# FFN of a hybrid decoder on eight cores: two gate/up tiles of the next group placed ahead of each down projection, the last tile ended by halves

**Profile.** The page is one execution under the profiler, slowest core; times in us unless marked ns, Lnnn a source line. Parts: engine busy times, 40 slices in busy tenths (PEclk is TensorE's granted clock), DMA queues, the critical chain, the costliest instruction groups (busy, mean ns, idle before and its releaser), DMA issues.

```text
span 1045.5 us, 18643 instructions; the slowest of 8 cores (1025.6 to 1045.5 us)
## 1 busy us (share of the span) xinstructions
PE 868.5 (83%) x6752; PEld 488.5 (47%) x6752; DVE 542.2 (52%) x865; ACT 477.9 (46%) x828; POOL 106.9 (10%) x158
## 2 busy tenths in 40 slices
PE   0156477898987979885789899999999999999986
PEld 0145365665655555552434344444444444444474
DVE  6976878988877878887223312331133212321131
ACT  4546357767575756645433721542135321411131
POOL 7502211111111101100004000000000000000000
PEclk9998599999988989896889999999999999999999
DMA  8864363653726363467724923300231003100220
GB/s 263 173 163 97 122 126 73 133 139 60 171 56 144 80 132 69 101 170 247 237 106 99 213 37 121 121 1 1 75 107 61 1 1 121 61 1 1 81 81 22
DMA packets 43196, 106.40 MB, mean 102 GB/s; under 512 B 5057, under 2 KB 18514, under 8 KB 41954
## 3 DMA queue, kind: packets, MB, share of 16 engines
q1 hardware_dynamic: 28994, 85.28, 25.2%
q0 software_dynamic: 14112, 19.93, 14.2%
HBM read 102.42 MB, written 34.23 MB: 131 GB/s over the span
## 4 chain that ended last, share of the span: by engine, by line
PE 62%; DVE 17%; ACT 9%; issue 7%; DMA 4%; DVEq 0%; ACTq 0%; SPq 0%
PE bankA L901 13%; PE bankV L901 13%; PE pairW L954 8%; PE pairO L954 7%; PE bankA L646 5%; DMA x1r<-x_scratch 3%; PE pairO L888 2%; PE bankA L659 2%; PE bankV L646 2%; DVE tp L1556 2%; DVE X L1569 1%; DVE X L1560 1%; PE pairW L868 1%; PE pairW L888 1%; PE pairW L858 1%
## 5 line engine op out<-in xcount | busy, mean ns | idle before, releaser
L1650 DVE TENSOR_TENSOR actT<-sgt,bankV 128x512 bf16<-128x512 f32 (+1 forms) x110 | 66.2, 607 | 219.8 <-PE bankV L901 177.7
L1231 ACT ACTIVATE sgt<-bankA 128x512 f32<-128x512 f32 (+1 forms) x110 | 57.6, 533 | 168.3 <-PE bankA L901 155.3
L901 PE MATMUL bankA<-h2T,wgA 128*128 128x512 bf16 (+1 forms) x440 | 92.2, 354 | 6.9 <-ACT sgt L1231 6.9
L901 PE MATMUL bankA<-h2T,wgB 128*128 128x512 bf16 (+1 forms) x440 | 90.6, 349 | 3.6 <-ACT sgt L1231 3.6
L901 PE MATMUL bankV<-h2T,wuA 128*128 128x512 bf16 (+1 forms) x440 | 91.8, 353 | 0.8 <-DVE actT L1650 0.8
L901 PE MATMUL bankV<-h2T,wuB 128*128 128x512 bf16 (+1 forms) x440 | 90.8, 350 | 0.0
L646 PE MATMUL bankA<-hT,win 128*128 128x256 bf16 (+3 forms) x648 | 81.3, 286 | 9.1 <-ACT vb L1043 6.8
L646 PEld LDWEIGHTS bankA<-hT,win 128*128 128x128 bf16 (+1 forms) x648 | 64.0, 105 | 21.3 <-issue 11.2
L901 PEld LDWEIGHTS bankA<-h2T,wgA 128*128 128x128 bf16 x440 | 40.4, 100 | 49.0 <-issue 9.7
L901 PEld LDWEIGHTS bankV<-h2T,wuA 128*128 128x128 bf16 x440 | 40.8, 100 | 43.6 <-issue 2.9
L901 PEld LDWEIGHTS bankV<-h2T,wuB 128*128 128x128 bf16 x440 | 40.1, 99 | 42.5 <-issue 1.8
(11 more groups left out here) (295 smaller groups left out, 1544.6 us busy)
## 6 DMA issues: line engine op xcount, KB each, us to landing
x_scratch<-xf SPq DMA_DIRECT2D x17, 512.0 KB, 3.7
x1r<-x_scratch SPq DMA_DIRECT2D x17, 512.0 KB, 5.5
x1o<-x_scratch SPq DMA_DIRECT2D x17, 512.0 KB, 4.4
wst<-w_in SPq DMA_DIRECT2D x8, 1032.0 KB, 8.9
xt<-xp SPq DMA_DIRECT2D x16, 512.0 KB, 6.2
xf<-xp SPq DMA_DIRECT2D x16, 512.0 KB, 11.3
yp<-ot SPq DMA_DIRECT2D x16, 512.0 KB, 2.9
wg_bf<-w_gate POOLq DMA_DIRECT2D x32, 176.0 KB, 4.4
```

Source lines behind the costliest of these rows:

```text
L901: ins = mm(bk[:, 0:ng], lhsT=wt[half][:, kt, c0:c0 + 128], rhs=h2T[:, kt, 0:ng], start=kt == 0, stop=kt == 7)
L1231: actv(sgt[ff % 2][:, 0:ng], bank("a", "gate", gi, ff)[:, 0:ng], AF.Silu).then_inc(*T.up("act_ffn", ("free", "gate", gi, ff), ("sgt", gi, ...
L1650: tt(actT[:, ff, 0:ng], sgt[ff % 2][:, 0:ng], bank("v", "up", gi, ff)[:, 0:ng], ALU.mult).then_inc(*T.up("dve_ffn", ("free", "up", gi, ff) ...
```

**Starting point.**

- time, median of 3 runs: 1043.59 us (1042.94 to 1044.5)
- span of the profiled execution, slowest core (core 4): 1045.5 us
- spans of the eight cores: 1025.6 to 1045.5 us
- PE busy over the span: 868.5 us, 83%
- DVE, ACT busy over the span: 542.2 us, 477.9 us (52%, 46%)
- share of PE in the chain that ended last: 62%
- mean granted TensorE clock, core 4: 0.939 of full speed

**Computes.**

```python
    x = x + rms_norm(mix, g_post_mix)

    h = rms_norm(x, g_pre_ffn)
    f = (jax.nn.silu(h @ w_gate) * (h @ w_up)) @ w_down
    x = x + rms_norm(f, g_post_ffn)
```

**Change tried.** Before the down projections of a group, PE makes the gate and up tiles 0 and 1 of the next group; ACT takes their SiLU there, and DVE their products behind the third down projection's output, since they overwrite actT, which the down projections read. Every group but the first then starts its own loop at tile 2. The second pair of `fnorm` moves one tile later, and in group 0 the first pair one tile earlier. The output norm of tile 15, the last of group 3, moves behind all gate/up tiles of group 4. The last tile, 16, is normed, multiplied and stored in two halves of 512 columns.

```diff
--- before.py
+++ after.py
@@ -263,6 +263,9 @@
     groups = [(g * GT, GT, yp, g * GT) for g in range(SEQ // GT)] + [(SEQ, 128, ys, 0)]
     gfirst = [0, 4, 8, 12, 16]
     TFF = NFF // 2
+
+    AHEAD = 2
+    LASTO = 16
 
     def nextgroup(gi):
         return list(range(gfirst[gi + 1], min(gfirst[gi + 1] + 4, 17))) if gi + 1 < len(groups) else []
@@ -576,6 +579,13 @@
                 o = gfirst[gi] + j
                 s.dma_start(out=x1o, in_=x1d[row0 + j * 128:row0 + (j + 1) * 128, :]).then_inc(
                     *T.up("dma_x1o", ("x1o", o), by=16))
+                if o == LASTO:
+                    for half in range(2):
+                        c = slice(512 * half, 512 * half + 512)
+                        s.wait_ge(*T.at("Oh", half))
+                        s.dma_start(out=ydst[yrow0 + j * 128:yrow0 + (j + 1) * 128, c], in_=ot[:, c]).then_inc(
+                            *T.up("dma_y", ("y_out", o), by=16))
+                    continue
                 s.wait_ge(*T.at("O", o))
                 s.dma_start(out=ydst[yrow0 + j * 128:yrow0 + (j + 1) * 128, :], in_=ot).then_inc(
                     *T.up("dma_y", ("y_out", o), by=16))
@@ -938,11 +948,14 @@
         for gi, (row0, ng, ydst, yrow0) in enumerate(groups):
             nt = ng // 128
             nxt = nextgroup(gi)
-            p.wait_ge(*T.at("h2T", gfirst[gi] + nt - 1))
-            for ff in range(TFF if gi == 0 else 0, NFF):
+            for ff in range(TFF if gi == 0 else AHEAD, NFF):
                 gate_up(gi, ff)
                 if nxt and ff in spots(gi):
                     ffn_tr(nxt.pop(0))
+            if gi + 1 < len(groups):
+                p.wait_ge(*T.at("h2T", gfirst[gi + 1] + groups[gi + 1][1] // 128 - 1))
+                for ff in range(AHEAD):
+                    gate_up(gi + 1, ff)
             if gi == 0:
                 p.wait_ge(*T.at("wd"))
             p.wait_ge(*T.at("actT", gi, NFF - 1))
@@ -953,6 +966,8 @@
                     for ff in range(NFF):
                         ins = mm(W[:, half * 512:(half + 1) * 512], lhsT=actT[:, ff, j * 128:(j + 1) * 128],
                                  rhs=wds[ff // 11][:, ff % 11, half * 512:(half + 1) * 512], start=ff == 0, stop=ff == NFF - 1)
+                    if o == LASTO and half == 0:
+                        full(ins, "downh", o)
                 full(ins, "down", o)
 
 
@@ -1261,6 +1276,27 @@
             a.copy(h2Ts[(n // 4) % 2][:, :, (n % 4) * 128:(n % 4 + 1) * 128], bank("w", "ftr", n).rearrange("p (q t) -> p q t", q=8)).then_inc(
                 *T.up("act_ffn", ("free", "ftr", n), ("h2T", n)))
 
+        def onorm(o):
+            s_ = fst2[o % 2]
+            a.wait_ge(*T.at("full", "down", o))
+            if o >= 1:
+                a.wait_ge(*T.at("y_out", o - 1))
+            seq("act_ffn", actv(ot, bank("o" if o % 2 else "w", "down", o), AF.Square, accum_out=s_[:, 0:1]))
+            seq("act_ffn", actv(s_[:, 1:2], s_[:, 0:1], AF.Ln, bias=eps_t, scale=1.0 / D))
+            actv(s_[:, 2:3], s_[:, 1:2], AF.Exp, scale=-0.5).then_inc(*T.up("act_ffn", ("ors", o)))
+
+        def lastnorm():
+            s_ = fst2[LASTO % 2]
+            a.wait_ge(*T.at("full", "downh", LASTO))
+            W = bank("w", "down", LASTO)
+            a.wait_ge(*T.at("actT", len(groups) - 1, NFF - 1))
+            seq("act_ffn", actv(sgt[0], W[:, 0:512], AF.Square, accum_out=s_[:, 0:1]), ("dsq", 0))
+            seq("act_ffn", actv(s_[:, 1:2], s_[:, 0:1], AF.Identity, bias=eps_t, scale=1.0 / D))
+            a.wait_ge(*T.at("full", "down", LASTO))
+            seq("act_ffn", actv(sgt[1], W[:, 512:1024], AF.Square, accum_out=s_[:, 3:4]), ("dsq", 1))
+            seq("act_ffn", actv(s_[:, 0:1], s_[:, 3:4], AF.Ln, bias=s_[:, 1:2], scale=1.0 / D))
+            actv(s_[:, 2:3], s_[:, 0:1], AF.Exp, scale=-0.5).then_inc(*T.up("act_ffn", ("ors", LASTO)))
+
         a.wait_ge(*T.at("x1_out", 16))
         a.wait_ge(*T.at("x1_out", 15))
         a.wait_ge(*T.at("states_out"))
@@ -1269,26 +1305,25 @@
         for gi, (row0, ng, ydst, yrow0) in enumerate(groups):
             nt = ng // 128
             nxt, sp_ = nextgroup(gi), spots(gi)
-            for ff in range(TFF if gi == 0 else 0, NFF):
+            for ff in range(TFF if gi == 0 else AHEAD, NFF):
                 gate_silu(gi, ff)
-                if ff == (12 if gi == 0 else 2):
+                if ff == (TFF if gi == 0 else 2):
                     for n in nxt[:2]:
                         fnorm(n)
-                if ff in sp_:
-                    k = sp_.index(ff)
-                    if k < len(nxt):
-                        fevac(nxt[k])
-                    if k + 2 < len(nxt):
-                        fnorm(nxt[k + 2])
-            for j in range(nt):
-                o = gfirst[gi] + j
-                s_ = fst2[o % 2]
-                a.wait_ge(*T.at("full", "down", o))
-                if o >= 1:
-                    a.wait_ge(*T.at("y_out", o - 1))
-                seq("act_ffn", actv(ot, bank("o" if o % 2 else "w", "down", o), AF.Square, accum_out=s_[:, 0:1]))
-                seq("act_ffn", actv(s_[:, 1:2], s_[:, 0:1], AF.Ln, bias=eps_t, scale=1.0 / D))
-                actv(s_[:, 2:3], s_[:, 1:2], AF.Exp, scale=-0.5).then_inc(*T.up("act_ffn", ("ors", o)))
+                if ff in sp_ and sp_.index(ff) < len(nxt):
+                    fevac(nxt[sp_.index(ff)])
+                if ff - 1 in sp_[:2] and sp_.index(ff - 1) + 2 < len(nxt):
+                    fnorm(nxt[sp_.index(ff - 1) + 2])
+            if gi + 1 < len(groups):
+                for ff in range(AHEAD):
+                    gate_silu(gi + 1, ff)
+            if ng == 128:
+                onorm(LASTO - 1)
+                lastnorm()
+            else:
+                for j in range(nt):
+                    if gfirst[gi] + j < LASTO - 1:
+                        onorm(gfirst[gi] + j)
 
 
     def dve_prog(v):
@@ -1660,6 +1695,28 @@
                 yield 19 + 3.5 * ff
                 gate_mul(0, ff)
 
+        def out_(o):
+            v.wait_ge(*T.at("ors", o))
+            seq("dve_ffn", stt(ot, bank("o" if o % 2 else "w", "down", o), fst2[o % 2][:, 2:3], gpf_row, ALU.mult, ALU.mult),
+                ("free", "down", o))
+            v.wait_ge(*T.at("x1o", o))
+            tt(ot, ot, x1o, ALU.add).then_inc(*T.up("dve_ffn", ("O", o)))
+
+        def lastout():
+            W, s_ = bank("w", "down", LASTO), fst2[LASTO % 2]
+            v.wait_ge(*T.at("y_out", LASTO - 1))
+            for half in range(2):
+                c = slice(512 * half, 512 * half + 512)
+                v.wait_ge(*T.at("dsq", half))
+                tt(ot[:, c], W[:, c], gpf_row[:, c], ALU.mult).then_inc(*T.up("dve_ffn"))
+            v.wait_ge(*T.at("ors", LASTO))
+            T.after(v, "dve_ffn")
+            v.wait_ge(*T.at("x1o", LASTO))
+            for half in range(2):
+                c = slice(512 * half, 512 * half + 512)
+                stt(ot[:, c], ot[:, c], s_[:, 2:3], x1o[:, c], ALU.mult, ALU.add).then_inc(
+                    *T.up("dve_ffn", ("Oh", half), ("O", LASTO)))
+
         pipeline(FRONT, MIDG, MIDS, BACK, None, TAIL)
         v.wait_ge(*T.at("mixer_pe"))
         v.wait_ge(*T.at("x1_out", 16))
@@ -1668,25 +1725,25 @@
         for gi, (row0, ng, ydst, yrow0) in enumerate(groups):
             nt = ng // 128
             nxt, sp_ = nextgroup(gi), spots(gi)
-            for ff in range(TFF if gi == 0 else 0, NFF):
+            for ff in range(TFF if gi == 0 else AHEAD, NFF):
                 gate_mul(gi, ff)
-                if ff == (12 if gi == 0 else 2):
+                if ff == (TFF if gi == 0 else 2):
                     for n in nxt[:2]:
                         fhn_(n)
-                if ff in sp_[:2]:
-                    k = sp_.index(ff) + 2
-                    if k < len(nxt):
-                        fhn_(nxt[k])
+                if ff - 1 in sp_[:2] and sp_.index(ff - 1) + 2 < len(nxt):
+                    fhn_(nxt[sp_.index(ff - 1) + 2])
             if gi == 0:
                 v.wait_ge(*T.at("gpf_row"))
-            for j in range(nt):
-                o = gfirst[gi] + j
-                O = ot
-                v.wait_ge(*T.at("ors", o))
-                seq("dve_ffn", stt(O, bank("o" if o % 2 else "w", "down", o), fst2[o % 2][:, 2:3], gpf_row, ALU.mult, ALU.mult),
-                    ("free", "down", o))
-                v.wait_ge(*T.at("x1o", o))
-                tt(O, O, x1o, ALU.add).then_inc(*T.up("dve_ffn", ("O", o)))
+            if ng == 128:
+                out_(LASTO - 1)
+                lastout()
+            else:
+                for j in range(nt):
+                    if j == nt - 1:
+                        for ff in range(AHEAD):
+                            gate_mul(gi + 1, ff)
+                    if gfirst[gi] + j < LASTO - 1:
+                        out_(gfirst[gi] + j)
 
     with es:
         if not known:
```

**After the run.**

| | before | after |
|---|---|---|
| time, median of four runs each | 1043.28 us (1042.94 to 1044.5) | 1052.30 us (1051.24 to 1054.11) |
| span of the profiled execution, slowest core | 1045.5 us (core 4) | 1050.3 us (core 5) |
| PE busy | 868.5 us | 869.7 us |
| mean granted clock of that core | 0.939 | 0.943 |

What follows compares the result with a forecast made beforehand. TensorE was taken to set the pace in the FFN, so each new wait is lost and each removed wait won. 1043.6 - 10 (gains) + 18 (stalls) + 4 (slow clock) gave about 1055 us, range 1046 to 1060.

Steps and rivals of the forecast that it cites:

- The idle: In groups 1 to 3, new TensorE stalls of about 6.7, 6.9 and, with one norm only, 4.3 us: 18 us.
- The low clock behind the idle: After each new idle in groups 1 to 3, a clock dip costing about 1.4 us; three times, some 4 us.
- The gains: In the FFN, time won ahead of down projections, at group 4's start and in the tail: together about 10 us.
- the wait ahead of four down projections: Down projections' wait for their last product; four of five covered, some 4.3 us won with the slower first matmul.
- group 4: At group 4's start, with its idle and low clock, moving tile 15's norm away gives some 3.4 us.
- the tail: The final 9.0 us without TensorE lose a table load and half of each long pass, some 2.6 us.
- The sum: Whole kernel: 1043.6 - 10 + 18 + 4, about 1055 us.
- The way to the other side: In the FFN, x1r comes in time for ACT not to hold TensorE; only gains stay, about 1034 us; chance faster 0.08.

**Why the prediction was right, and which terms it mis-sized.**

The prediction was 1055 us in a range of 1046 to 1060; 1052.3 was measured.

**The main cause** is that two of the five gate/up tiles that covered ACT's wait for the next group's input were spent ahead of the down projections. Behind the SiLU of tile 2, ACT does two norms for the next group in groups 1 and 2, and one in group 3. Their input is loaded only behind the last output of the group before; in group 1 this chain ends 16.4 us after the last down projection, with or without the change. Five tiles of 3.45 us (17.3 us) just covered it; three (10.4 us) do not. TensorE newly stands idle for 6.7, 6.7 and 4.5 us and then runs some microseconds at a low clock. This was shown from three sides. With those norms two tiles later, so that five tiles cover the chain again, the changed kernel took 1026.7 us and the idle was 1.1 us in all. With the input loaded during the second output tile of the group before, and the norms left where they were, it took 1029.3 us. And the kernel before, given three tiles of cover by moving the norms two tiles forward, took 1069.6 us with the same idle of 6.8 us and not one early tile.

**The idle** was predicted as 6.7, 6.9 and 4.3 us, 18 in all, and measured as 17.9 us on the slowest core (6.7, 6.7 and 4.5), of which 17.3 us were new: the kernel before had 0.6 us in group 2. This step held within 0.2 us for each idle.

**The low clock behind the idle** was the step that was mis-sized. The prediction took 1.4 us for each of three times, some 4, from the start of group 4 in the kernel before, where 3.1 us passed at a granted clock of 0.54 on the core that it read. Behind the new idles the first gate and up tile took 3.57 and 1.94 us in group 1, 3.57 and 2.82 in group 2, 3.57 and 2.66 in group 3, against 1.73 each, which is 2.1, 2.9 and 2.8 us lost, 7.8 together. The length of the idle alone does not set this price: the shortest of the three, 4.5 us in group 3, cost more than the 6.7 us of group 1. Nor does the traffic of the DMA engines, whose busy share in the three slow stretches was 0.61, 0.49 and 0.00. And the price that the prediction took was not the same on every core: in that very execution another core had the same idle before group 4, 2.7 us, and went on at a granted clock of 1.00. What sets the price stays open.

**The gains** were predicted as 4.3 for the wait ahead of four down projections, 3.4 for group 4 and 2.6 for the tail. The first gave 4.8 us (four times 1.05 us of idle and 0.16 of a slower first matmul). Group 4 gave 3.1 us: 24.1 became 19.3, of which 1.8 are the two tiles that moved ahead. The tail gave 3.4 us, 9.0 becoming 5.6. What the prediction did not have is group 0: its first norms moved from behind tile 12 to behind tile 11 and its second ones a tile later, and TensorE's idle ahead of a gate tile there, 2.2 to 3.8 us on the eight cores before, was 2.2 us at most after. From the first tile behind the mixer to the first down projection it took 48.2 us with two tiles more (6.9 us) and without the wait of 1.05, against 43.8: 1.4 us won. With the early tiles left out and the shifted norms kept, it took 42.4 us, 1.3 us won. The size is uncertain by a microsecond or so: in the kernel before with its norms moved two tiles forward, whose group 0 is unchanged, this stretch took 45.0 us. Together the gains were 12.7 us instead of 10.3.

**The sum**: 17.9 - 0.6 + 7.8 - 12.7 is 12.4 us. The FFN alone, from its first tile behind the mixer to the end, became 11.6 us longer (474.8 to 486.4 us, medians of the six cores whose trace holds every matmul of it), so the ledger closes there within 0.8 us. The kernel, whose time is that of its slowest core, became 9.0 us slower. On the two slowest cores themselves the FFN grew by 10.0 us, from 478.2 to 488.2 in one profiled execution of each kernel: the slowest core of the kernel before had lost more than the others in group 0 (46.5 us to its first down projection against the median of 43.8). Ahead of the FFN the change leaves the code as it was, and the cores reached the FFN between 551.2 and 567.7 us before and between 554.1 and 564.3 us after. That spread is wider than what is left to account for, so the last microsecond or two are not assigned. The prediction's near hit owes something to luck: the cost of the low clock (7.8 us instead of 4) and the gains (12.7 instead of 10.3) were each taken too small, and the one error set off much of the other.

**The way to the other side** that it named, x1r in time, was the right one: when its load was issued earlier, the idles in groups 1 to 3 shrank to 0.8 us in all and the kernel took 1029.3 us, 1.4% less than before, where the prediction had put about 1034 for this case. In the change itself nothing brought the load forward.

TensorE's two rates show in the rows: eight matmuls of 512 columns took 3.57 us behind the idle and 1.73 us later, a ratio of 2.06. The Trainium skill's page "TensorE: Matmul & The Clock Gate", Part 1, says that the array's default state is the throttled one and that activity releases it, at 1.2 and 2.4 GHz. The trace agrees: the granted clock was 0.64 over the 5.5 us behind the idle and 1.00 in the next 5.2 us, with TensorE at work throughout.

**What to carry to other kernels.**

Before work is pulled ahead of a stage, count what it covered where it stood: here two tiles that filled a wait of 1.05 us were two fifths of the cover of a 16.4 us chain of a load, two norms and two table loads, on an engine that runs its program in order. Where tiles are moved ahead, whatever sits "behind tile 2" must move on by as many tiles, or its load must start earlier; either repair turned a loss of 0.9% into a gain of 1.4 to 1.6%. In a pipeline bound by TensorE, price an idle of several microseconds at its length plus a range for the slow stretch behind it: on the slowest core here 2.1 to 2.9 us more behind idles of 4.5 to 6.7 us. One stretch read on one core, as the 1.4 us of the prediction, is too narrow a base.

**What the runs showed of the hardware that was not expected.**

The slow stretch behind an idle was not of one length: 3.1 us at 0.54 behind a nearly idle 3.3 us, but 5.5 us at 0.64 and 6.5 us at 0.56 behind idles of 6.7 us, and 6.25 us at 0.57 behind an idle of 4.5 us. The idles of 6.7 us thus cost 8.8 and 9.6 us in all (6.7 + 2.1 in group 1, 6.7 + 2.9 in group 2). An idle of 0.9 us, with the norms two tiles later, left the tiles behind it at a granted clock of 1.00.

The same idle did not have the same price on two cores of one execution. At the start of group 4 in the kernel before, TensorE idled 1.9 and then 0.8 us on core 4 and on core 5 alike. Core 4 then ran 32 matmuls in 3.1 us at a granted clock of 0.54; core 5 ran 55 at 1.00 (length, PE, PEld, DVE, ACT, POOL, granted clock, DMA share, GB/s of core 5):

```profile
996.70:1000.00 3.30, 0.66 (x9) 0.46 (x8) 2.81 (x4) 1.94 (x5) 0.00 (x0) 1.00 0.00 0
1000.00:1003.10 3.10, 3.06 (x55) 3.09 (x56) 0.95 (x4) 0.89 (x4) 0.00 (x0) 1.00 0.81 281
```

From group 3's last down projection to group 4's first one, the eight cores took 23.3 to 26.2 us there, and 19.2 to 19.5 us after the change, where that idle is gone and two short tiles (1.8 us) have moved out of this stretch.
